# Stores of keys and values on GpSimd, and two weight places used once, in a decoder step on eight cores

**Profile.** How to read it: one execution, slowest core, us unless ns; L and a number is a source line. 1 busy time by engine, 2 the same in 40 slices (tenths; PEclk the granted TensorE clock), 3 DMA queues, 4 the chain that set the end, 5 groups by cost and what they waited for, 6 DMA issues and landing times.

```text
span 952.9 us, 11723 instructions; the slowest of 8 cores (944.1 to 952.9 us)
## 1 busy us (share of the span) xinstructions
PE 905.1 (95%) x4056; PEld 665.9 (70%) x4056; DVE 626.1 (66%) x533; ACT 495.8 (52%) x527; POOL 110.9 (12%) x74
## 2 busy tenths in 40 slices
PE   4999999999999999999999899999899989899997
PEld 3788888888888888667666766776566655556654
DVE  3564433444343446858875298899988879778886
ACT  4442312222212223566865268778777566677764
POOL 0000000000000006337393010000000006000000
PEclk9999999999999999999999799999999999999999
DMA  8633222223222223644435779999999999999992
GB/s 218 203 137 129 89 88 89 89 101 115 95 89 88 89 93 129 216 153 162 155 117 103 224 214 334 340 338 321 340 343 337 330 337 253 145 335 343 335 338 105
DMA packets 31722, 191.94 MB, mean 201 GB/s; under 512 B 5760, under 2 KB 6080, under 8 KB 10032
## 3 DMA queue, kind: packets, MB, share of 16 engines
q1 hardware_dynamic: 24992, 179.06, 57.1%
q0 software_dynamic: 2624, 9.33, 3.4%
q10 hardware_dynamic: 4048, 2.80, 1.7%
HBM read 189.87 MB, written 1.30 MB: 201 GB/s over the span
## 4 chain that ended last, share of the span: by engine, by line
PE 72%; DMA 12%; DVE 8%; ACT 4%; issue 4%; ACTq 1%; DVEq 0%; SPq 0%
PE ps L545 47%; PE ps L615 17%; DMA w_more<-weights 6%; DVE w_lo L1357 5%; DMA w_raw<-weights 4%; ACT w_hi L965 2%; PE ps L626 2%; DMA x<-xt 1%; PE ps L920 1%; PE ps L698 1%; PE ps L722 1%; PE ps L740 1%; PE ps L710 1%; ACTq L1121 0%; PE ps L680 0%
## 5 line engine op out<-in xcount | busy, mean ns | idle before, releaser
L1357 DVE TENSOR_TENSOR w_lo<-w_raw,w_hi 128x2048 fp32r<-128x2048 f32 x105 | 243.5, 2325 | 68.8 <-ACT w_hi L965 68.3
L965 ACT ACTIVATE w_hi<-w_raw 128x2048 fp32r<-128x2048 f32 x105 | 200.4, 1911 | 131.7 <-PE ps L545 84.7
L545 PE MATMUL ps<-h_hi,w_hi 128*128 128x512 f32 x480 | 193.0, 402 | 14.2 <-DVE h_lo L1363 13.6
L545 PE MATMUL ps<-h_hi,w_lo 128*128 128x512 f32 x480 | 190.8, 397 | 0.0
L545 PE MATMUL ps<-h_lo,w_hi 128*128 128x512 f32 x480 | 190.5, 397 | 0.0
L1357 DVE TENSOR_TENSOR w_lo<-w_more,w_hi 128x2048 fp32r<-128x2048 f32 x57 | 129.6, 2288 | 21.3 <-ACT w_hi L965 20.9
L615 PE MATMUL ps<-w_hi,n_hi 128*96 128x512 f32 x308 | 123.5, 401 | 11.2 <-DVE w_lo L1357 6.0
L965 ACT ACTIVATE w_hi<-w_more 128x2048 fp32r<-128x2048 f32 x57 | 109.0, 1915 | 36.0 <-DMA w_more<-weights 21.3
L615 PE MATMUL ps<-w_hi,n_lo 128*96 128x512 f32 x308 | 121.4, 394 | 0.0
L615 PE MATMUL ps<-w_lo,n_hi 128*96 128x512 f32 x308 | 121.0, 393 | 0.0
L545 PEld LDWEIGHTS ps<-h_hi,w_hi 128*128 128x128 f32 x480 | 91.0, 190 | 37.8 <-issue 17.0
(11 more groups left out here) (235 smaller groups left out, 1081.1 us busy)
## 6 DMA issues: line engine op xcount, KB each, us to landing
w_raw<-weights SPq DMA_DIRECT2D x109, 1024.0 KB, 13.2
w_more<-weights SPq DMA_DIRECT2D x60, 1024.0 KB, 19.0
x<-xt ACTq DMA_DIRECT2D x4, 512.0 KB, 12.0
w_raw<-weights SPq DMA_DIRECT2D x2, 512.0 KB, 7.4
con<-consts SPq DMA_DIRECT2D x1, 384.0 KB, 10.9
out_y<-x_tok SPq DMA_DIRECT2D x2, 192.0 KB, 2.1
out_k<-k_t ACTq DMA_DIRECT2D x1, 256.0 KB, 12.4
s_conv<-state POOLq DMA_DIRECT2D x1, 240.0 KB, 9.0
```

The lines of the kernel that those rows point to most:

```text
L545: ins = pe.matmul(slot(o), wt[:, pair_slot(u), w], mv[:, k, 0:SEQ], start=first and n == 0, stop=last and n == 2)
L965: act.activation(w_hi[:, n % SPLIT, :], raw(u), ACT.Copy).then_inc(split_hi, 1)
L1357: dve.tensor_tensor(w_lo[:, n % SPLIT, :], raw(SPLITS[n]), w_hi[:, n % SPLIT, :].bitcast(F32), ALU.subtract).then_inc(split_lo, 1)
```

**Timings so far.**

| what | value |
|---|---|
| median of 3 runs | 957.11 us (953.59 to 968.04) |
| the profiled execution | 954.52 us |
| its span on the slowest core (core 6) | 952.9 us |
| spans of the eight cores | 944.1 to 952.9 us |
| busy share of the span: TensorE, its weight load | 95%, 70% |
| busy share: VectorE, ScalarE, GpSimd | 66%, 52%, 12% |
| DMA, mean over the span | 201 GB/s |
| chain that ended last: TensorE, DMA, VectorE, ScalarE | 72%, 12%, 8%, 4% |
| of it, transfers into `w_more` and into `w_raw` | 6% and 4% |

**Task.**

```python
for i in range(2):
    x = x + 0.5 * swiglu(rmsnorm(x), ffn1_wg[i], ffn1_wu[i], ffn1_wd[i])
    h = rmsnorm(x)
    if i == 0:
        q, k, v = qkv_project(h, w_qkv, q_gain, k_gain)   # q and k are normed per head
        x = x + sb_attend(q, k, v, bias) @ w_o            # the samples also see 512 cached tokens each
    else:
        x = x + conv_module(h)                            # in, depthwise 31 taps, layer norm, out
    x = x + 0.5 * swiglu(rmsnorm(x), ffn2_wg[i], ffn2_wu[i], ffn2_wd[i])
    x = x + sigmoid(rmsnorm(x) @ ple_w_gate[i]) * (p[i] @ ple_w_proj[i])
# also returned: the new keys k and values v, and the convolution's last inputs
```

**Patch.** GpSimd, behind its work on the pages, issues the five stores of keys and values that ScalarE issued. The units `U_OUT + 4` and `U_OUT + 5` get a place of their own each, in memory that attention has done with: `once_k` is free when all keys are made (`k_ok`), `once_p` when GpSimd has done its page sums (`pv_ok`). The ring of `w_raw` then takes `U_OUT + 6` and `U_OUT + 7`, and `w_more` begins at `U_OUT + 8`. GpSimd's later loads wait for the split of `U_OUT + 4`.

```diff
+        if u in ONCE:
+            place.append(RAW + MORE + ONCE.index(u))
+            before.append(None)
+            uses.append(1)
+            continue
...
-MORE_FROM = U_OUT + 6
+ONCE = (U_OUT + 4, U_OUT + 5)
+MORE_FROM = U_OUT + 8
...
+        once_k, = stage_memory(R_T + 3 * ROW, ("once_k", [P, UNIT], F32))
+        once_p, = stage_memory(R_A + PG * D * 4, ("once_p", [P, UNIT], F32))
+        w_once = (once_k[:, :], once_p[:, :])
...
+            if p >= RAW + MORE:
+                return w_once[p - RAW - MORE]
...
             for u in range(1, UNITS):
                 if u == MORE_FROM:
                     sp.wait_ge(unit_used, U_OUT)
+                if u == ONCE[0]:
+                    sp.wait_ge(k_ok, KD)
+                if u == ONCE[1]:
+                    sp.wait_ge(pv_ok, NS * (2 * PG - 1))
                 if RAW_BEFORE[u] is not None:
                     raw_free(sp, RAW_BEFORE[u])
                 sp.dma_start(raw(u), weights[u]).then_inc(raw_in[RAW_PLACE[u]], 16)
...
-            def values_stored(first, last):
-                c = slice(first * P, last * P)
-                act.dma_start(out_v[:, c], v_tok[P - OWN:P, PG - 1, c]).then_inc(v_out, 16)
...
-                    if n == EARLY_VALUES - 1:
-                        act.wait_ge(v_ok, EARLY_VALUES)
-                        values_stored(0, EARLY_VALUES)
-                elif what == "keys_stored":
-                    act.wait_ge(k_ok, KD)
-                    act.dma_start(out_k, k_t[:, :, SEQ - OWN:SEQ]).then_inc(k_out, 16)
-                    act.dma_start(out_ks, k_t[:, :, 0:NS]).then_inc(k_out, 16)
...
-            act.wait_ge(v_ok, KD)
-            values_stored(EARLY_VALUES, KD)
...
             projection(0)
-            act.wait_ge(vs_ok, KD)
-            act.dma_start(out_vs, v_s[:, :, :]).then_inc(vs_out, 16)
...
+            def values_stored(first, last):
+                c = slice(first * P, last * P)
+                pool.wait_ge(v_ok, last)
+                pool.dma_start(out_v[:, c], v_tok[P - OWN:P, PG - 1, c]).then_inc(v_out, 16)
+
+            pool.wait_ge(k_ok, KD)
+            pool.dma_start(out_k, k_t[:, :, SEQ - OWN:SEQ]).then_inc(k_out, 16)
+            pool.dma_start(out_ks, k_t[:, :, 0:NS]).then_inc(k_out, 16)
+            values_stored(0, EARLY_VALUES)
+            values_stored(EARLY_VALUES, KD)
+            pool.wait_ge(vs_ok, KD)
+            pool.dma_start(out_vs, v_s[:, :, :]).then_inc(vs_out, 16)
+
+
             pool.wait_ge(x_ok, 2)
+            split_wait(pool, ONCE[0])
             pool.dma_start(p_t[:, :, :], pt).then_inc(late_in, 16)
```

More of the change, by code:

```diff
@@ L358, in build_program @@
         ps = ctx.enter_context(nc.psum_tensor("ps", [P, 8, 512], F32))
-        raw_in = [sem(f"raw_in{n}") for n in range(RAW + MORE)]
+        raw_in = [sem(f"raw_in{n}") for n in range(RAW + MORE + len(ONCE))]
         x_in = [sem(f"x_in{n}") for n in range(4)]
```

**After the run.** Change in run time: -0.51%.

The changed kernel takes 950.4 us (median of 22 runs) against 955.82 us for the kernel before, run beside it (22 runs): a ratio of 0.9949, 95% interval 0.9936 to 0.9961, which is 4.9 us. The profiled execution took 951.98 us. Times are medians of all runs, while the ratios (and the differences worked out from them) and the figures over cores leave out the few runs in which a die was slowed by a lower clock. Kernels are compared only on the same chip.

A forecast was written before the change was run, and what follows sets the result against it. The prediction took TensorE's dependency chain at the end of attention, then the weight stream behind it, to set the pace: 957.1 - 3 (stores) - 4 (places) = 950 us, between 943 and 957 eight times in ten.

The forecast's parts named there:

- The stores' term: End of attention: moving ScalarE's stores to GpSimd removes at most 5.0 us from TensorE's chain of waits; counted as 3 us.
- The places' term: Weight stream behind attention: two more units land in idle DMA time, a lead of 6.2 us; counted as 4 us.
- That the keys' store leaves late and holds the first normed block: Rival: GpSimd's stores leave late, first normed block waits; some 8 us delay, neither gain, 965 us; no separate chance given.
- That SyncE stands on GpSimd's page sums: Rival: in-order SyncE issues the following units late; some 8 us delay, neither gain, 965 us; no separate chance given.

**Why the sum came out, with one term too large and one partner unseen.**

The main cause of the measured gain (ratio 0.9949) is that the keys' two stores left ScalarE's queue. With all stores moved and no extra places the kernel took 949.54 us against 954.03 us before (0.9957, by the ratio 4.1 us), and 941.81 against 945.02 us on another chip (0.9974, 2.5 us); with only the keys' two moved it took 940.44 us there (0.9953, 4.4 us). The whole change took 948.21 us on the first of these chips (0.9942).

**The stores' term, 3 us of 5.0 us on the chain: right in size, partly by luck, and the reason only half right.** The prediction read the issues of three stores in the slowest core's chain, 0.65, 0.68 and 3.65 us, as what these stores cost. The 3.65 us were not the values' store's own: with only the keys' stores moved away, the same store from the same queue took 0.54 or 0.55 us on all eight cores. It had stood behind the keys' stores. Nor was it every core's: in the trace before, six cores had 1.04 to 1.20 us there and two had 3.64 and 3.65 us, and TensorE idled for it on those two alone (1.82 and 1.87 us). The trace that the term was read from thus holds under 2 us of it, on two cores, while the runs gave 2.5 to 4.4 us. One of the two was the slowest core, and the time of a run is its slowest core: from the kernel before to the stores alone, the slowest core's distance from its run's median fell from 5.3 to 2.9 us, the median core's span only from 946.8 to 945.2 us. The rest must be sought in runs without a trace, of which the spans and mean granted clocks of all cores are known. In 28 runs of the kernel before, on these two chips, 23 of the 224 cores have a clock of 0.986 or less and spans some 5 us longer than the others', and in 13 of these runs the slowest core is one of them. In 40 runs of the kernels with the keys' stores off ScalarE such cores are 2 of 320. With the stores left on ScalarE and the places added, where the traced issue was 7.08 us or more on every core, they are 28 of 48. That fits an issue still longer than 3.65 us on about one core in ten of the kernel before, but no trace shows one.

**The places' term, 4 us of a lead of 6.2 us: this is the step that failed.** "I count 4 us of it" should have been 1 to 2 us. The lead did reach ScalarE: from the stores alone to the whole change, its wait for weights fell from 41.4 to 35.2 us in the mean of eight cores, 6.2 us. But TensorE's wait for finished splits fell from 8.0 to 6.9 us, and the time from 949.54 to 948.21 us, 1.3 us (1.7 us by the means, 95% interval about 0.8 to 2.6 us). The prediction did look at the right row, TensorE's 9.7 us of waits for splits beside ScalarE's 28.2 + 21.3 us for weights, and cut the lead to 4 us by it. But that row is a ceiling and not a share: of 8.0 us the lead took 1.1. And the stretch behind attention that two more units were to fill, with the DMA engines 0.68 busy, was read from one of the idlest cores; the eight had 0.60 to 0.97. Which of TensorE's waits a lead of weights can shorten wasn't worked out beforehand, nor is it shown here.

**The price that the prediction didn't see.** With the places alone, and the stores left in ScalarE's queue, the kernel took 952.37 us against 945.02 us (1.0084). SyncE stands until the keys are made and then issues four units within 4 us, just when the keys' stores go out; the values' store behind these then took 7.08 to 10.34 us to issue on all cores, and TensorE idled 7.84 us on the slowest and then ran at the clock's lower level (granted clock 0.50 from 525 to 530 us). With the keys' stores on GpSimd and the same four units, that issue was back at 0.54 to 0.55 us and the time at 948.52 us (0.9946). The sum of two separate terms was thus the wrong form; the places are worth something only because the keys' stores moved.

**The rivals.** That the keys' store leaves late and holds the first normed block: it leaves in time. GpSimd issues it at 510.39 us, it lands 14.9 us later, and the block runs at 550.5 us. That SyncE stands on GpSimd's page sums: it does stand, but on the keys. It issued a unit of the ring at 497.63 us before and issues none between 484.56 and 509.84 us after, when the last keys are made; the unit that waits for the page sums follows 0.42 us behind. What that costs by itself wasn't tried, but it is part of the change that came out faster.

**The time.** 950 us was forecast and 950.4 us measured, and that it is so close is luck: the sum began at 957.1 us, while the kernel before took 955.82 us over more runs. The gain itself was forecast at 7 us and is 4.9 us, the places' term being 1 to 3 us too large.

**What to carry to other kernels.**

A DMA issue that looks long in an engine's queue may be paying for what stands ahead of it in that queue: move what stands ahead of it to another queue first, then look again. A longer prefetch is worth at most what the bounding engine itself waits, not what the engines that feed it wait, and here it was worth much less. Where the time is that of the slowest of several cores, compare all cores and several runs before a row of the slowest one is put into a sum.

**What the runs showed of the hardware.**

The issue of one and the same 192 KB store from ScalarE's queue took from 0.54 to 10.34 us, by what was in the queue and the engines: 0.54 or 0.55 us with no keys ahead, whether one weight unit had just been issued or four; 1.04 to 3.65 us behind the keys' stores and beside one weight unit; 7.08 to 10.34 us behind the keys' stores and beside four. Why it was long on two cores only in the second case is open. The engine does no arithmetic meanwhile (9.34 us without a row, on the core shown). The keys' stores are of many small rows, of 256 bytes and of 8 bytes. The page's line of ScalarE's queue, before and then after, shows that the five stores were 2,384 packets and 0.54 MB there:

```profile
q10 hardware_dynamic: 4048, 2.80, 1.7%
```

```profile
q10 hardware_dynamic: 1664, 2.26, 0.9%
```

GpSimd's queue, before and then after, has only 224 packets more for the same 0.54 MB:

```profile
q0 software_dynamic: 2624, 9.33, 3.4%
```

```profile
q0 software_dynamic: 2848, 9.87, 3.5%
```

From GpSimd the same keys' stores took 0.94 and 0.98 us, and the values' store behind them 0.56 us, with the four units in flight: there the queue did not hold the issuer up. The Trainium skill, page "DMA: Bandwidth & Descriptors", section "Issuing engines are not separate DMA queues", says that issuing from several engines "will only save the time on the sequencer it takes to initiate the DMA, which is usually small relative to the DMA itself". The traces fit that: from ScalarE's queue the keys' store landed 12.4 us after its issue beside one weight unit (core 6 before) and 20.2 us beside four (core 5 with the places alone). The time saved was small in most cores before (1.1 us of an issue) and not small behind the burst (9.20 us on the core shown, where the store landed 21.9 us after its issue). The same page of the Trainium skill, section "Why small descriptors are slow (HBM only)", puts a fixed cost on every packet. These runs neither bear it out nor contradict it: from 520 to 530 us after, while the stores drain from GpSimd's queue, the DMA engines are 0.87 busy at only 96 GB/s, but there the five stores count a tenth of the packets. No run varies the size of the rows, so whether the rows' size, the number of packets or the mere number of stores ahead holds ScalarE's queue is open; shown is that the keys' two stores do.

And the chips differ: the unaltered kernel took 945.02 us on one and 954.03 us on another, nearly twice the change's effect. The traces show one part of it: with the stores alone moved, ScalarE waited 15.2 us for weights on the first chip (540 to 945 us, mean of eight cores) and 41.4 us on the second, TensorE 4.9 and 8.0 us for splits.
